# The last down projection by seven products: plain parts to the front of each pair, the products' weight rests on VectorE

**Trace summary.** One profiled execution on the slowest core, in us unless ns is written; L12 is line 12 of the kernel. 1 busy time (PEld: TensorE's weight loads), 2 busy tenths in 40 slices (PEclk: granted clock), 3 DMA queues, 4 the chain that ended last, 5 costly groups with the idle time before them and its releaser, 6 DMA issues.

```text
span 1128.6 us, 15763 instructions
## 1 busy us (share of the span) xinstructions
PE 1106.1 (98%) x5272; PEld 944.0 (84%) x5272; DVE 689.2 (61%) x1176; ACT 518.5 (46%) x836; POOL 485.0 (43%) x224
## 2 busy tenths in 40 slices
PE   9999999999999999999999999999999999996998
PEld 7888888888888888889999998888888888874876
DVE  6787774544545612226888889688544545498663
ACT  6233444434444332335777778455444444433331
POOL 4355435444344445444232223344444453433763
PEclk9999999999999999999999999999999999997999
DMA  7233323232222333332323223122332322222332
GB/s 263 76 111 97 115 89 98 88 112 91 95 95 75 83 101 100 88 117 85 98 77 101 85 94 94 57 94 94 112 106 80 111 93 88 77 63 70 93 95 76
DMA packets 46845, 108.21 MB, mean 96 GB/s; under 512 B 4657, under 2 KB 20273, under 8 KB 46801
## 3 DMA queue, kind: packets, MB, share of 16 engines
q1 hardware_dynamic: 44320, 103.37, 28.7%
q10 hardware_dynamic: 2480, 4.27, 1.4%
HBM read 105.48 MB, written 2.15 MB: 95 GB/s over the span
## 4 chain that ended last, share of the span: by engine, by line
PE 87%; DVE 7%; POOL 2%; DMA 2%; ACT 1%; issue 1%; DVEq 0%; SPq 0%; ACTq 0%
PE bank L1546 17%; PE bank L1548 17%; PE bank L1547 17%; PE spt L1546 5%; PE spt L1547 5%; PE spt L1548 5%; PE bank L1793 4%; PE bank L1795 4%; PE bank L1794 4%; POOL wl L623 2%; DMA raw<-w_down 2%; PE obank L1896 2%; PE spt L1878 1%; DVE raw L1310 1%; PE spt L1867 1%; PE spt L1868 1%
## 5 line engine op out<-in xcount | busy, mean ns | idle before, releaser
L592 POOL TENSOR_TENSOR wl<-raw,wh 128x1024 fp32r<-128x1024 f32 (+2 forms) x190 | 418.0, 2206 | 584.2 <-ACT wh L634 584.0
L1547 PE MATMUL bank<-xl,wh 128*128 128x512 f32 x776 | 301.9, 389 | 0.0
L1546 PE MATMUL bank<-xh,wh 128*128 128x512 f32 x776 | 301.9, 389 | 0.0
L1548 PE MATMUL bank<-xh,wl 128*128 128x512 f32 x776 | 301.9, 389 | 0.0
L634 ACT ACTIVATE wh<-raw 128x1024 fp32r<-128x1024 f32 (+2 forms) x190 | 182.8, 966 | 83.3 <-PE spt L1548 62.7
L1211 DVE TENSOR_TENSOR work<-bank,rstd 128x512 f32<-128x512 f32 x88 | 60.6, 691 | 217.7 <-PE bank L1548 217.6
L1547 PEld LDWEIGHTS bank<-xl,wh 128*128 128x128 f32 x776 | 145.7, 188 | 30.3
L1548 PEld LDWEIGHTS bank<-xh,wl 128*128 128x128 f32 x776 | 145.7, 188 | 30.2
L1546 PEld LDWEIGHTS bank<-xh,wh 128*128 128x128 f32 x776 | 145.7, 188 | 30.2
L1546 PE MATMUL spt<-both_parts,wh 128*128 128x512 f32 x324 | 127.3, 393 | 7.1 <-POOL wl L623 5.0
L1547 PE MATMUL spt<-both_parts,wh 128*128 128x512 f32 x324 | 126.8, 391 | 0.0
(11 more groups left out here) (247 smaller groups left out, 1553.4 us busy)
## 6 DMA issues: line engine op xcount, KB each, us to landing
raw<-w_up SPq DMA_DIRECT2D x88, 512.0 KB, 3.2
raw<-w_qkv SPq DMA_DIRECT2D x32, 384.0 KB, 3.4
raw<-w_down SPq DMA_DIRECT2D x20, 384.0 KB, 3.1
raw<-w_in SPq DMA_DIRECT2D x14, 512.0 KB, 3.4
raw<-w_down SPq DMA_DIRECT2D x20, 320.0 KB, 2.9
raw<-w_down SPq DMA_DIRECT2D x12, 448.0 KB, 3.4
raw<-w_out SPq DMA_DIRECT2D x8, 512.0 KB, 3.3
work<-bias_rows ACTq DMA_DIRECT2D x16, 256.0 KB, 4.0
```

Source lines behind the costliest of these rows:

```text
L592: nc.gpsimd.tensor_tensor(wl[s][:, 0:n], raw[s][:, 0:n], plain(wh[s][:, 0:n]), ALU.subtract).then_inc(s_lo, 1)
L1546: mm(dst, wh[s][:, w], hi, start=first, stop=False)
L1547: mm(dst, wh[s][:, w], lo, start=False, stop=False)
L1548: return mm(dst, wl[s][:, w], hi, start=False, stop=last)
```

**Old kernel.**

| what | value |
|---|---|
| median of 3 runs | 1130.64 us |
| profiled execution | 1130.39 us, span 1128.6 us |
| busy share of the span | TensorE 98%, VectorE 61%, ScalarE 46%, GpSimd 43% |
| chain that ended last | PE 87%, DVE 7%, POOL 2%, DMA 2%, ACT 1% |
| load of 448 KB of `w_down`, issue to landing | 3.4 us (median of 12) |
| load of 512 KB (`w_up`) | 3.2 us (median of 88) |

**Computes.**

```python
def conv_glu_ffn(xn, w_up, conv_w, conv_b, w_down):
    u = causal_dwconv3(xn @ w_up, conv_w) + conv_b
    gate, up = jnp.split(u, 2, axis=-1)
    return (jax.nn.silu(gate) * up) @ w_down      # [512, 2816] @ [2816, 1024]

def reference(...):
    for layer in range(DEPTH):                     # DEPTH = 2
        ...                                        # mixer or attention, added to x
        x = x + conv_glu_ffn(rmsnorm(x, ffn_norm[layer]), ...)
    return x
```

**Patch.** The plain parts move: in the first two pairs "upper" and "lower" come right after "a" and "b", in the third pair "upper" does and "lower" stays last. The rests of the seven products' weights (`wl = raw - wh`) go from GpSimd to VectorE, but for "a" and "b" of the first pair; GpSimd keeps the plain parts. The pieces "c" and "d" are now loaded when the rests of the plain parts are made, into their buffers, and the weight sums of a pair are made in that pair. In `t_forms` ScalarE first copies the low parts of the activations to PSUM, and VectorE adds from there. "abcd" starts a bank of its own instead of adding to the chain's. The core of the diff (left out: the buffers' bookkeeping, ScalarE's order in the third pair, the joins, and VectorE's `very_last_pair`, which has the same parts as `last_pair`):

```diff
-FORMS = ("a", "b", "acd", "ac", "cd", "upper", "abcd", "d", "lower")
-FORM = {name: n for n, name in enumerate(FORMS)}
-UNITS = U_FORM + (PAIRED := KT // 2 - 1) * len(FORMS)
+PAIRED = KT // 2 - 1
+FORMS = (("a", "b", "upper", "lower", "acd", "ac", "cd", "abcd", "d"),) * 2 + (
+    ("a", "b", "upper", "acd", "ac", "cd", "abcd", "d", "lower"),)
...
-            for s, name in enumerate("abcd"):
+            for s, name in enumerate(("a", "b", "upper", "lower")):
                 sp.wait_ge(s_lo, U_DOWN1 + RING + s + 1)
                 piece_load(1, name)
             for pair in range(1, PAIRED + 1):
-                rest_made(pair, "acd")
-                sp.wait_ge(s_v, sum_ready(pair, "abcd"))
-                piece_load(pair, "lower")
-                rest_made(pair, "ac")
-                piece_load(pair, "upper")
+                rest_made(pair, "upper")
+                piece_load(pair, "c")
+                if pair < PAIRED:
+                    rest_made(pair, "lower")
+                    piece_load(pair, "d")
                 store(2 * pair - 2)
                 store(2 * pair - 1)
                 if pair < PAIRED:
-                    for name, before in (("a", "upper"), ("b", "abcd"), ("c", "d"), ("d", "lower")):
-                        rest_made(pair, before)
-                        piece_load(pair + 1, name)
+                    sp.wait_ge(s_v, sum_ready(pair, "abcd"))
+                    rest_made(pair, "ac")
+                    piece_load(pair + 1, "a")
+                    piece_load(pair + 1, "b")
+                    rest_made(pair, "abcd")
+                    piece_load(pair + 1, "upper")
+                    rest_made(pair, "d")
+                    piece_load(pair + 1, "lower" if pair + 1 < PAIRED else "d")
+                else:
+                    rest_made(pair, "ac")
+                    piece_load(pair, "lower")
...
-            for pair in range(1, PAIRED + 1):
-                for name in FORMS:
-                    u, src = form_unit(pair, name), form_source(pair, name)
-                    n = src.shape[1]
-                    pool.wait_ge(s_hi, u + 1)
-                    nc.gpsimd.tensor_tensor(wl[u % RING][:, 0:n], src, plain(wh[u % RING][:, 0:n]),
-                                            ALU.subtract).then_inc(s_lo, 1)
-
+            def form_rest(pair, name):
+                u, src = form_unit(pair, name), form_source(pair, name)
+                n = src.shape[1]
+                pool.wait_ge(s_hi, u + 1)
+                pool.wait_ge(s_lo, u)
+                nc.gpsimd.tensor_tensor(wl[u % RING][:, 0:n], src, plain(wh[u % RING][:, 0:n]),
+                                        ALU.subtract).then_inc(s_lo, 1)
+
+            for name in ("a", "b", "upper", "lower"):
+                form_rest(1, name)
+            for pair in range(2, PAIRED + 1):
+                form_rest(pair, "upper")
+                form_rest(pair, "lower")
...
+            def low_copies(g):
+
+                group = T_GROUPS[g]
+                for n, (lower, right, b) in enumerate(((0, 1, n2_bank), (1, 1, t4_bank), (0, 0, n1_bank),
+                                                       (1, 0, t4_bank))):
+                    if n == 3:
+                        act.wait_ge(s_traw, 4 * g + 1)
+                    elif g:
+                        act.wait_ge(s_tlo, 4 * (g - 1) + (2, 4, 1)[n])
+                    nc.scalar.activation(t_sums(b, group), plain(h_part(group, lower, right, 1)),
+                                         ACT.Copy).then_inc(s_copied, 1)
+
...
             def last_down():
+                tiles = 3 * KT
+                low_copies(0)
                 ahead(U_DOWN1, 0, 1, DOWN)
                 round_t(0)
                 ahead(U_DOWN1, 0, 2, DOWN)
+                low_copies(1)
                 ahead(U_DOWN1, 0, 3, DOWN)
                 round_t(1)
                 ahead(U_DOWN1, 1, 0, DOWN)
+                low_copies(2)
                 round_form(1, "a")
                 round_t(2)
                 round_form(1, "b")
+                low_copies(3)
+                round_form(1, "upper")
                 round_t(3)
-                round_form(1, "acd")
-                for pair in range(1, PAIRED + 1):
-                    round_form(pair, "ac")
+                round_form(1, "lower")
+                for pair in range(1, PAIRED):
                     if pair > 1:
-                        act.wait_ge(s_x, 3 * KT + 2 * pair - 1)
+                        act.wait_ge(s_x, tiles + 2 * pair - 1)
                     else:
                         act.wait_ge(s_tlo, 4 * len(T_GROUPS))
                     keep_sum(pair, "a", kept_up[:])
+                    round_form(pair, "acd")
+                    round_form(pair, "ac")
                     round_form(pair, "cd")
+                    round_form(pair, "abcd")
                     if pair > 1:
-                        act.wait_ge(s_x, 3 * KT + 2 * pair)
+                        act.wait_ge(s_x, tiles + 2 * pair)
                     keep_sum(pair, "acd", kept_left)
-                    round_form(pair, "upper")
-                    round_form(pair, "abcd")
                     round_form(pair, "d")
+                    round_form(pair + 1, "a")
                     act.wait_ge(s_upper, pair)
                     keep_sum(pair, "cd", kept_up[:])
-                    round_form(pair, "lower")
-                    if pair < PAIRED:
-                        round_form(pair + 1, "a")
-                        round_form(pair + 1, "b")
-                        round_form(pair + 1, "acd")
+                    round_form(pair + 1, "b")
+                    round_form(pair + 1, "upper")
+                    if pair + 1 < PAIRED:
+                        round_form(pair + 1, "lower")
...
-                def value(dst, lower, right):
-                    return nc.vector.tensor_tensor(dst, plain(h_part(group, lower, right, 0)),
-                                                   plain(h_part(group, lower, right, 1)), ALU.add)
-
-                h12, h21, t3 = t_values(group)
-                h22 = t4 = t_sums(t_bank[0], group)
-                h11 = n1 = t_sums(t_bank[1], group)
-                n2 = t_sums(t_bank[2], group)
-                link(value(h12, 0, 1))
-                link(value(h22, 1, 1))
+                def value(n, dst, lower, right, low):
+                    dve.wait_ge(s_copied, 4 * g + n + 1)
+                    nc.vector.tensor_tensor(dst, plain(h_part(group, lower, right, 0)), low,
+                                            ALU.add).then_inc(s_value, 1)
+
+                h12, h21 = t_sums(bv_sb, group), t_sums(acc_sq, group)
+                h22 = t4 = t_sums(t4_bank, group)
+                h11 = n1 = t_sums(n1_bank, group)
+                n2, t3 = t_sums(n2_bank, group), t_sums(rstd, group)
+                value(0, h12, 0, 1, n2)
+                value(1, h22, 1, 1, h22)
...
-                for n, (form, src) in enumerate(((T3, t3), (N1, n1), (N2, n2), (T4, t4))):
-                    dve.wait_ge(s_thi, 4 * g + n + 1)
+                for form, rounded, src in ((N1, 2, n1), (N2, 3, n2), (T3, 1, t3), (T4, 4, t4)):
+                    dve.wait_ge(s_thi, 4 * g + rounded)
                     nc.vector.tensor_tensor(t_part(group, form, 1).bitcast(F32R), src, t_part(group, form, 0),
...
+            def rest_form(pair, name):
+                u, src = form_unit(pair, name), form_source(pair, name)
+                n = src.shape[1]
+                dve.wait_ge(s_hi, u + 1)
+                dve.wait_ge(s_lo, u)
+                nc.vector.tensor_tensor(wl[u % RING][:, 0:n], src, plain(wh[u % RING][:, 0:n]),
+                                        ALU.subtract).then_inc(s_lo, 1)
+
...
-                upper, lower = 2 * pair, 2 * pair + 1
-                left, right = sides
-                done(pair, "b")
-                joined(pair, 1, kept_up[:], right_bank)
-                dve.wait_ge(s_joined, 3 * pair - 2)
-                fold(upper, left, halves(kept_up), ALU.add).then_inc(s_upper, 1)
-                done(pair, "cd")
-                joined(pair, 3, kept_up[:], lower_bank)
-                dve.wait_ge(s_joined, 3 * pair - 1)
-                link(fold(lower, right, halves(kept_up), ALU.subtract))
-                done(pair, "upper")
+                if pair > 1:
+                    upper_left(pair)
+                for name in ("cd", "ac", "acd"):
+                    weight_sum(pair, name)
+                rest_form(pair, "acd")
+                rest_form(pair, "ac")
+                weight_sum(pair, "abcd")
+                if pair == 1:
+                    upper_left(pair)
                 dve.wait_ge(s_upper, pair)
-                link(nc.vector.tensor_tensor(x[:, upper, :], plain_bank[0], x[:, upper, :], ALU.add))
-                done(pair, "abcd")
-                fold(upper, right, halves(chain_bank), ALU.add).then_inc(s_x, 1)
-                if pair < PAIRED:
```

(226 more changed lines are left out.)

**Estimate beforehand.** In the last 110 us TensorE does most of the chain but is starved: about 23 us lost to stops and clock, about 10 left, so 1130.6 - 13 = 1117.6. Predicted 1117.5 us, 8 in 10 between 1111 and 1127.

**Outcome.** Run time went down by 1.8%.

The changed kernel takes 1110.57 us (median of 4 runs, 1110.47 to 1110.62) against 1130.62 us before (median of 4, 1129.45 to 1131.02): ratio 0.9824, 95% interval 0.9807 to 0.9841.

What follows compares the result with a forecast made beforehand.

Steps and rivals of the forecast that it cites:

- What is lost before, 23 us, as 18.1 us of stops and 5 us of clock: Last 110 us before the change: TensorE's waits of 11.0, 5.0 and 2.1 us plus 5 us of clock, about 23 us.
- The plain parts cover the making of the sums: First pair: plain parts, which need no sums, go ahead of the waiting products and cover the making of the sums.
- The sums of activations come off sooner because one operand lies in PSUM: Shared chain of VectorE and GpSimd: sums of activations come off it faster with one operand in PSUM; no size given.
- A stop of 4 us ahead of the first pair's "acd", with 2 us of clock: First pair: a TensorE stop of about 4 us would remain, with clock loss of 2 us.
- The chain from the rest of "lower" to the rest of "acd": Load, three sums, rounding and rest: some 11 to 12 us, against 5.5 to 7 us of plain matmuls left.
- 1 to 2 us of stop in each later pair, 1 to 2 us at the start: TensorE stops expected to remain: 1 to 2 us in each later pair, 1 to 2 us at "b" and "upper".
- The other side: VectorE becomes the chain at 2 us an operation: VectorE at 2 us beside GpSimd: 6 us stops before "acd", 3 us clock per pair; about 1135 us; slower, chance 0.08.

**Why the prediction had the direction right and the size wrong.**

The change took the kernel from 1130.62 to 1110.57 us. The main cause is that the work that prepares the products of the last down projection (sums of activations, sums of weights, rests) no longer keeps TensorE waiting: its stops went from 18.1 to 4.8 us, none is longer than 1.4 us, and the granted clock, which stood at 0.50 behind the longest stops before, is 1.00 in every window of 4 us from 984 us on, which goes with the other 6.6 us of the span. No single part of the change does this. Taken out of the changed kernel, the copies of the low parts to PSUM cost 10.2 us (1120.82 us), the new order 8 to 9 us (1118.97 us), and VectorE's rests 7.0 us (1117.61 us); each figure is uncertain by some 2 us, so the first two can't be ranked. Alone, the order brings 4.3 us (1126.44 us) and the copies 5 to 6 us (1124.57 us). The three losses add to more than the 20 us, in stops (6.3, 6.3 and 3.2 us, 15.8 where 13.3 were won) as in clock (4.5, 2.2 and 3.0 us, 9.7 where 6.6 were won): the parts shorten the same stops, and without one of them the others bring less. VectorE's rests alone in the old order were not run, so their share by themselves stays open.

The forecast was 1117.5 us, 7 us too long. The step that failed is the stop that was forecast ahead of the first pair's first product of sums, "acd": 4 us, with 2 us of clock. It measured 1.05 us with no clock lost, which makes 5 of the 7 us. The steps in turn:

- *What is lost before, 23 us, as 18.1 us of stops and 5 us of clock.* Nearly right: the clock was worth 6.6 us. (5.0 of the 18.1 us are three stops of 1.0, 2.2 and 1.8 us, one in each pair.)
- *The plain parts cover the making of the sums.* Right, but in full only once the sums are quicker: with the order alone 14.2 us of stops remain, one of 5.0 us ahead of the first pair's "b" and one of 4.2 us ahead of its "acd". The plain parts cannot help "b", which stands before them and waits on ScalarE's list behind the third group of sums of activations.
- *The sums of activations come off sooner because one operand lies in PSUM.* Right, but it was given no number of its own. The copies shorten them by 8.3 us (to 30.2 us from 38.5 us without the copies, in the same order). The rows that priced it were in the trace of the kernel before: VectorE's add of two SBUF operands took 0.69 us with GpSimd idle and 1.01 to 2.50 us when it started inside a GpSimd operation, the one at 994.61 us ending 0.55 us after GpSimd did (three of the rows, from the timelines of GpSimd and VectorE, stand below this item). By these rows it waits GpSimd out rather than being slowed. The Trainium skill states this ("SBUF — State Buffer", section "SBUF: two separate sides"): the port pair that VectorE and GpSimd share is an exclusive lock, and whichever starts first, a GpSimd operation or a VectorE operation with two SBUF inputs (the latter only against a GpSimd operation that reads SBUF), holds it for the whole instruction while the other waits. The trace agrees: with one operand in PSUM the add took 0.70 us beside GpSimd.

```profile
994.07 2.21 POOL L592 TENSOR_TENSOR wl<-raw,wh 128x768 fp32r<-128x768 f32 x1 [2.02 <-ACT wh L634]
```

```profile
994.61 2.22 DVE L1263 TENSOR_TENSOR bank<-both_parts 128x512 f32<-128x512 f32 x1
1018.23 0.69 DVE L1263 TENSOR_TENSOR spt<-both_parts 128x512 f32<-128x512 f32 x1
```

- *A stop of 4 us ahead of the first pair's "acd", with 2 us of clock.* This is the step that failed, the most mis-sized term of the sum: the stop was 1.05 us, with no clock lost. The chain from the rest of "lower" to the rest of "acd" was put at 11 to 12 us, with VectorE's operations at about 2 us each, the price beside a busy GpSimd. But the change itself takes GpSimd's work away: after the rest of "lower" it does nothing from 1025.7 to 1048.5 us, so three sums and the rest took 1.09 us each (1.98 us was the mean of a sum before). From 1025.65 us (the end of that rest) the chain took 9.6 us, load included, and as "upper" had only started at 1023.26 us, the plain matmuls covered 8.7 us of it and not 5.5 to 7.
- *1 to 2 us of stop in each later pair, 1 to 2 us at the start.* In the second pair there was none; in the third 0.80 us. A stop of 0.44 us ahead of the first pair's "cd" was not forecast. At the start, ahead of "b" and "upper" and of the first product, it was 0.20 + 0.93 + 1.35 = 2.5 us, somewhat more than forecast.
- *The other side: VectorE becomes the chain at 2 us an operation.* It did not: 16 rests took 1091 ns on average. The price of 2 us was seen only beside GpSimd at work: with the products' rests given back to GpSimd an addition to `x` took 2.33 us in place of 0.42, and a sum of weights 2.98 us in place of 1.09.

The sum, then: about 10 us were expected to stay and 4.8 did; 24.7 us were there to win and not 23. Both errors point the same way.

**What to carry to other kernels.**

Before pricing a VectorE operation with two SBUF operands from a trace, look at whether GpSimd is inside an operation when it starts; if the change empties GpSimd there, take the undisturbed price. Where VectorE and GpSimd share a stretch, try one operand in PSUM: here a ScalarE copy of 0.6 us brought an add that had taken up to 2.50 us beside GpSimd to 0.70 us. When TensorE is fed by a chain of several engines, reordering its work to cover the chain pays only as far as the chain is shorter than the cover, so shorten and cover together, and count the clock behind each stop that disappears.

**What was not expected of the hardware.**

Stops of some 2 us lowered the clock in some places and not in others. Ahead of the second tile's last part a stop of 2.1 us left it at 1.00 (before the change, and without the copies). A stop of 2.19 us in the second pair before the change was followed by a clock of 0.80 and 0.77 (windows of 4 us from 1076 us on), where with the copies alone in the old order stops of 2.22 and 2.27 us in the second and third pair left it at 1.00. The 2.08 us ahead of "acd" with the products' rests on GpSimd brought it to 0.66 over 4 us, a mixture of its two levels, 0.50 and 1.00: matmuls of 512 columns took 0.63 us until 1040.2 us and 0.39 us from 1040.8 us on. The stops of 2.8 to 8.2 us all lowered it, those of up to 2.0 us did not. What sets the stops of 2.1 to 2.3 us apart stays open.
